# Modulation rows formed during the feed-forward instead of during the first mixer

**Trace summary.** One profiled execution on the slowest core, in us unless ns is written; L12 is line 12 of the kernel. 1 busy time (PEld: TensorE's weight loads), 2 busy tenths in 40 slices (PEclk: granted clock), 3 DMA queues, 4 the chain that ended last, 5 costly groups with the idle time before them and its releaser, 6 DMA issues. The chain is left out here.

```text
span 2399.5 us, 25420 instructions
## 1 busy us (share of the span) xinstructions
PE 2162.0 (90%) x9926; PEld 1250.5 (52%) x9926; DVE 872.5 (36%) x1710; ACT 439.2 (18%) x835; POOL 263.3 (11%) x508
## 2 busy tenths in 40 slices
PE   8999999999999998998887787799899988888786
PEld 4354448888877875463322232388554733222222
DVE  2255626666536449241111100463472411011114
ACT  2222411000002017111000000110482201000001
POOL 3122102000000002111111011000131111111110
PEclk9999999999999999999999899999999999999999
DMA  7558826222122114089999999811203699999997
GB/s 272 184 200 287 294 78 239 91 80 96 60 92 91 51 58 163 35 323 417 407 429 427 425 420 416 328 70 36 73 1 140 254 419 414 428 427 427 426 423 284
DMA packets 130470, 586.99 MB, mean 245 GB/s; under 512 B 18024, under 2 KB 29680, under 8 KB 105548
## 3 DMA queue, kind: packets, MB, share of 16 engines
q1 hardware_dynamic: 114912, 548.72, 57.2%
q0 software_dynamic: 14864, 36.76, 4.2%
q10 hardware_dynamic: 604, 0.27, 0.1%
HBM read 571.31 MB, written 30.65 MB: 251 GB/s over the span
## 5 line engine op out<-in xcount | busy, mean ns | idle before, releaser
L2522 PE MATMUL ps<-ring,arena 128*64 128x512 f32 x1920 | 454.6, 614 | 94.6 <-ACT arena L2571 51.9
L2522 PEld LDWEIGHTS ps<-ring,arena 128*64 128x64 f32 x1920 | 143.5, 141 | 375.2 <-issue 282.7
L2560 PE MATMUL ps<-ring,arena 128*64 128x512 f32 x928 | 230.6, 654 | 45.4 <-DMA ring<-in_expert_w_down 33.7
L2600 DVE TENSOR_TENSOR arena<-ps,arena 128x512 f32<-128x512 f32 x32 | 22.1, 692 | 518.4 <-PE ps L2522 518.4
L2560 PEld LDWEIGHTS ps<-ring,arena 128*64 128x64 f32 x928 | 77.3, 149 | 178.7 <-issue 163.3
L2605 DVE TENSOR_TENSOR arena<-ps,arena 128x1024 f32<-128x1024 f32 x30 | 36.7, 1225 | 308.2 <-PE ps L2560 308.2
L1183 PE MATMUL ps<-hT,ring 128*128 128x256 f32 x640 | 141.6, 379 | 0.0
L1183 PEld LDWEIGHTS ps<-hT,ring 128*128 128x128 f32 x640 | 121.5, 190 | 16.5
L2571 ACT ACTIVATE arena<-ps,mod 128x128 f32<-128x128 f32 x128 | 48.1, 456 | 331.0 <-PE ps L2512 331.0
L1183 PE MATMUL ps<-ring 128*128 128x256 f32 x480 | 106.9, 379 | 0.0
L1569 PE MATMUL ps<-ring 128*128 128x256 f32 x480 | 106.0, 379 | 0.0
(11 more groups left out here) (449 smaller groups left out, 3091.2 us busy)
## 6 DMA issues: line engine op xcount, KB each, us to landing
ring<-in_expert_w_gate SPq DMA_DIRECT2D x60, 2048.0 KB, 17.2
ring<-in_expert_w_up SPq DMA_DIRECT2D x58, 2048.0 KB, 17.6
ring<-in_expert_w_down SPq DMA_DIRECT2D x56, 2048.0 KB, 18.4
ring<-in_ada_w SPq DMA_DIRECT2D x24, 2048.0 KB, 10.9
ring<-in_diff_w_in SPq DMA_DIRECT2D x6, 2048.0 KB, 8.2
ring<-in_sb_w_in SPq DMA_DIRECT2D x6, 2048.0 KB, 16.5
ring<-in_ffn_w_gate SPq DMA_DIRECT2D x5, 2048.0 KB, 12.8
ring<-in_ffn_w_val SPq DMA_DIRECT2D x5, 2048.0 KB, 8.0
```

Source lines behind the costliest of these rows:

```text
L2522: mm = pe.matmul(k.ps[slots, 2 + kind, :], k.xT[:, c, slots], w[:, c, :], start=(c == 0), stop=(c == KD - 1))
L2560: mm = pe.matmul(k.ps[slots, 5 + half, :], k.hTt[:, c, slots], w[:, c, half * 512:(half + 1) * 512], start=(c == 0), stop=(c == KH - 1))
L2600: dve.tensor_tensor(k.hid[:, :], k.ps[:, 3, :], k.sg[:, :], ALU.mult).then_inc(m.hidden, 1)
```

**Old kernel.**

- time, median of 3 runs: 2403.36 us (2400.47 to 2404.11)
- span of the profiled execution: 2399.5 us
- PE busy: 2162.0 us (90%)
- DVE busy: 872.5 us (36%)
- ACT busy: 439.2 us (18%)
- POOL busy: 263.3 us (11%)
- DMA, mean over the span: 245 GB/s

**Reference program.**

```
mod[l] = silu(c) @ ada_w[l] + ada_b[l]        # c: 1024; ada_w[l]: 1024 x 6144; l = 0, 1
shift1, scale1, gate1, shift2, scale2, gate2 = split(mod[l], 6)
h = rms_norm(x, norm1_g[l]) * (1 + scale1) + shift1      # likewise norm 2
x = x + gate1 * attention(h)                             # likewise the experts, with gate2
```

**Patch.** The modulation leaves the first block. During the feed-forward, ring slot 3 is lent to it, in two halves of 1 MB: 48 loads of 256 columns each. ScalarE multiplies each of the eight row chunks by its entries of silu(c) in place, GpSimd folds eight chunks to one in three additions, and after every four loads (one of the twelve rows) TensorE sums over the partitions with matmuls against ones: ahead of the products in a group, behind them in a down step. SyncE issues the loads between those of the weights, two behind the first and then four behind each. ScalarE copies the sums out of PSUM and stores the row to DRAM. The weights of the feed-forward run through three slots instead of four.

```diff
@@ first_block_tensor
-        modulate(ada)
...
@@ the feed-forward
+MOD_ORDER = [(l, v) for l in range(2) for v in (0, 1, 3, 4, 2, 5)]
+MOD_PARTS = 4
+MOD_W = 256
+MOD_LOADS = MOD_PARTS * len(MOD_ORDER)
+MOD_SLOT = 3
+MOD_SUMMED = {2 * i + (5 if i < 8 else 4): i for i in range(len(MOD_ORDER))}
+MOD_SCALED = 2
...
+def mod_load(sp, k, h):
+    if h >= 2:
+        sp.wait_ge(k.s.mod_added, h - 1)
...
+    sp.dma_start(dst, rows_strided(k.ada_w[l])[:, :, c0:c0 + MOD_W]).then_inc(k.s.mod_loaded[h % 2], 16)
+
+def mod_sums_tensor(pe, k, step):
+    i = MOD_SUMMED[step]
...
+    pe.wait_ge(k.s.mod_added, MOD_PARTS * (i + 1))
+    cols = slice(HALF_T, HALF_T + MOD_W)
+    for g in range(MOD_PARTS):
+        mm = pe.matmul(k.ps[32 * g:32 * g + 32, mod_bank(step), cols], k.ones[:, 0:32], k.mod_acc[:, g, :], start=True, stop=True,
+                       skip_group_check=True)
+    mm.then_inc(k.s.mod_summed, 1)
+
+def mod_scaled_scalar(act, k, step):
+    for h in range(MOD_SCALED * max(step - 1, 0), min(MOD_SCALED * step, MOD_LOADS)):
+        act.wait_ge(k.s.mod_loaded[h % 2], 16 * (h // 2 + 1))
+        part = mod_buffer(k, h).rearrange("p (k n) -> p k n", k=KD)
+        for c in range(KD):
+            ins = act.activation(part[:, c, :], part[:, c, :], ACT.Copy, scale=k.cvec[:, c:c + 1])
+        ins.then_inc(k.s.mod_scaled, 1)
+
+def mod_row_scalar(act, k, step):
...
+    act.copy(k.mod_row, k.ps[:, mod_bank(step), HALF_T:HALF_T + MOD_W]).then_inc(k.s.mod_taken, 1)
+    act.wait_ge(k.s.mod_taken, i + 1)
+    for g in range(MOD_PARTS):
+        act.dma_start(k.mod_rows[l, v:v + 1, g * MOD_W:(g + 1) * MOD_W], k.mod_row[32 * g:32 * g + 1, :]).then_inc(k.s.row_out, 16)
+
+def mod_added_gpsimd(pool, k, ch, loads):
+    for h in loads:
+        i, g = divmod(h, MOD_PARTS)
+        part = mod_buffer(k, h)
+        pool.wait_ge(k.s.mod_scaled, h + 1)
+        for n in (4 * MOD_W, 2 * MOD_W):
+            ch.link(pool.tensor_tensor(part[:, 0:n], part[:, 0:n], part[:, n:2 * n], ALU.add))
+        if g == 0 and i:
+            pool.wait_ge(k.s.mod_summed, i)
+        pool.tensor_tensor(k.mod_acc[:, g, :], part[:, 0:MOD_W], part[:, MOD_W:2 * MOD_W], ALU.add).then_inc(k.s.mod_added, 1)
...
@@ ffn_tensor, group
+        if group in MOD_SUMMED:
+            mod_sums_tensor(pe, k, group)
         for n in PRODUCTS:
+            if n == 7 and group in MOD_SUMMED:
+                pe.wait_ge(s.mod_taken, MOD_SUMMED[group] + 1)
...
@@ ffn_scalar, group
         act.copy(k.first_product, k.ps[:, 4 * (group % 2) + 3, 0:HALF_T]).then_inc(s.ffn_first_out, 1)
+        mod_row_scalar(act, k, group)
+        mod_scaled_scalar(act, k, group)
...
@@ sync
                 k.stream1.load(sp, n)
+                for h in k.mod_loads_after.get(n, ()):
+                    mod_load(sp, k, h)
```

More of the change, by code:

```diff
@@ L258, in tokens @@
     return mm
-GATE_JOB, B_GATE_JOB, ADA_JOB = 23, 24, 32
-ADA_PIECES = 24
-JOBS_1 = ADA_JOB + ADA_PIECES
+GATE_JOB, B_GATE_JOB, JOBS_1 = 23, 24, 32
 FIRST_JOBS = (4, 5, 6, 7, 0, 1, 2, 3, 16, 17, 18)
 FIRST_BANKS = (0, 1, 0, 1, 0, 2, 3, 0, 2, 3, 0)
-FIRST_ADA = 4
-STEPS = ((19, 1), (20, 1), (21, 1), (22, 1), (8, 1), (9, 1), (10, 1), (11, 1), (12, 2), (13, 2), (14, 2), (15, 2))
+STEPS = (19, 20, 21, 22, 8, 9, 10, 11, 12, 13, 14, 15)
 STEP_UNITS = 3
@@ L279 @@
 A_NORM_STEP = 7
-ADA_BANK = 1
 def step_gates(n):
@@ L288, in job_order @@
 def job_order():
[L289 to L295, removed]
+    order = list(FIRST_JOBS)
+    for n, j in enumerate(STEPS):
+        order += [j, *step_gates(n)]
+    return order
 JOB_POSITION = {j: n for n, j in enumerate(job_order())}
@@ L303, in job_count @@
     return JOB_POSITION[j] + 1
-MAIN_JOBS = [j for j in job_order() if j < ADA_JOB]
-EMPTIED_ALL = len(MAIN_JOBS) + 1
+MAIN_JOBS = job_order()
+EMPTIED_ALL = len(MAIN_JOBS)
 def emptied(j):
@@ L496, in turn_outputs @@
             mm.then_inc(s.out_turned, 1)
[L498 to L509, removed]
     first = k.norms[0]
@@ L522, in first_block_tensor @@
             parameters_tensor(pe, k)
-    ada = 0
     for j in FIRST_JOBS[4:]:
         w_in_job(j)
-        if j in FIRST_JOBS[-FIRST_ADA:]:
-            modulate(ada)
-            ada += 1
     def gate(j):
@@ L544, in first_block_tensor @@
     todo = block_units()
-    for n, (j, pieces) in enumerate(STEPS):
+    for n, j in enumerate(STEPS):
         gates = step_gates(n)
@@ L548, in first_block_tensor @@
         unit(*todo.pop(0))
-        if pieces > 1:
-            modulate(ada)
-        ada += pieces - 1
         w_in_half(j, 1)
@@ L561, in first_block_tensor @@
     turn_outputs(s.A_normed)
-    for a in range(ada, ADA_PIECES):
-        unit(*todo.pop(0))
-        modulate(a)
     for u in todo:
@@ L660, in first_block_scalar @@
     act.activation(k.sp_e[:, :], k.sp_e[:, :], ACT.Exp, scale=-1.0).then_inc(s.par_act, 1)
-    act.wait_ge(s.lb_arg, 1)
+    act.wait_ge(s.par_vector, 1)
     act.activation(k.lb_e[:, :], k.lb_e[:, :], ACT.Exp).then_inc(s.par_act, 1)
-    act.wait_ge(s.cond_landed, 16)
+    act.wait_ge(s.rows_landed, 16 * (len(PARAM_ROWS) + 1))
     act.activation(k.cvec[:, :], k.cvec[:, :], ACT.Silu).then_inc(s.par_act, 1)
@@ L701, in first_block_scalar @@
     empty(18)
-    for n, (j, _) in enumerate(STEPS):
+    for n, j in enumerate(STEPS):
         preps_until(STEP_UNITS * (n + 1) if n + 1 < len(STEPS) else len(units))
@@ L723, in first_block_scalar @@
     roots((2, 3))
-    act.wait_ge(s.main_done, JOBS_1)
-    act.copy(k.part, k.ps[:, ADA_BANK, :]).then_inc(s.main_emptied, 1)
     head_norm(4, 1)
@@ L729, in first_block_scalar @@
         act.copy(k.oT[:, 6 + f, :], k.ps[:, 2 + f, :]).then_inc(s.C_emptied, 1)
-    act.wait_ge(s.main_emptied, EMPTIED_ALL)
-    for g in range(4):
-        act.dma_start(k.mod_parts[g, :].rearrange("(a n) -> a n", n=512), k.part[32 * g:32 * g + ADA_PIECES, :]).then_inc(s.row_out, 16)
 def first_block_vector(dve, k, ch):
@@ L741, in first_block_vector @@
     lb = k.cols_of("lower")
-    dve.tensor_tensor(k.lb_e[:, :], lb, lb, ALU.subtract).then_inc(s.lb_arg, 1)
+    dve.tensor_tensor(k.lb_e[:, :], lb, lb, ALU.subtract).then_inc(s.par_vector, 1)
     dve.wait_ge(s.par_act, 3)
@@ L750, in first_block_vector @@
     ch.link(dve.tensor_scalar(k.sp_x[:, :], k.sp_e[:, :], 2.0, None, ALU.add))
[L751 to L755, removed]
+    dve.reciprocal(k.sp_x[:, :], k.sp_x[:, :]).then_inc(s.par_vector, 1)
     for t in range(A_TILES):
@@ L1001, in softplus @@
         e, x, y, z = k.sp_e, k.sp_x, k.sp_y, k.sp_z
-        pool.wait_ge(s.sp_recip, 1)
+        pool.wait_ge(s.par_vector, 2)
         ch.link(pool.tensor_tensor(x[:, :], e[:, :], x[:, :], ALU.mult))
@@ L1014, in softplus @@
         pool.tensor_scalar(k.sp8n[:, :], y[:, :], -LRU_C, None, ALU.mult).then_inc(s.par_pool, 1)
-    pool.memset(k.cond[:, :, :], 0.0).then_inc(s.cond_clear, 1)
     softplus()
@@ L1044, in first_block_gpsimd @@
         pool.tensor_tensor(k.oT[:, 2 + t, :], k.xb[:, t, B_TAPS - 1:], k.gg[:, t, :], ALU.mult).then_inc(s.oT_pool, 1)
+    return ch
 HALF_T = T // 2
@@ L1063, with mod_bank, mod_buffer @@
 FIRST_HALF, LAST_HALF = slice(0, HALF_T), slice(HALF_T, T)
+MOD_ORDER = [(l, v) for l in range(2) for v in (0, 1, 3, 4, 2, 5)]
[5 more added lines that the diff above has]
+MOD_SCALED = 2
+MOD_STEPS = 4
+def mod_bank(step):
+    return 4 * (step % 2) + 2 if step < GROUPS_FFN else (7 if step < GROUPS_FFN + 4 else 6)
+def mod_buffer(k, h):
+    at = (h + 1) % 2 * KD * MOD_W
+    return k.ring[:, MOD_SLOT, at:at + KD * MOD_W]
@@ new lines, in mod_load @@
+def mod_load(sp, k, h):
+    if h >= 2:
+        sp.wait_ge(k.s.mod_added, h - 1)
+    elif h == 1:
+        sp.wait_ge(k.s.ffn_plain, 2)
+    l, v = MOD_ORDER[h // MOD_PARTS]
+    c0 = v * D + h % MOD_PARTS * MOD_W
+    dst = mod_buffer(k, h).rearrange("p (k n) -> p k n", k=KD)
+    sp.dma_start(dst, rows_strided(k.ada_w[l])[:, :, c0:c0 + MOD_W]).then_inc(k.s.mod_loaded[h % 2], 16)
+def mod_sums_tensor(pe, k, step):
+    i = MOD_SUMMED[step]
+    if step in (GROUPS_FFN + 2, GROUPS_FFN + 6):
+        pe.wait_ge(k.s.mod_taken, i)
+    pe.wait_ge(k.s.mod_added, MOD_PARTS * (i + 1))
[4 more added lines that the diff above has]
+    mm.then_inc(k.s.mod_summed, 1)
@@ new lines, in mod_scaled_scalar @@
+def mod_scaled_scalar(act, k, step):
[6 more added lines that the diff above has]
+def mod_row_scalar(act, k, step):
+    if step not in MOD_SUMMED:
+        return
+    i = MOD_SUMMED[step]
+    l, v = MOD_ORDER[i]
+    act.wait_ge(k.s.mod_summed, i + 1)
+    act.wait_ge(k.s.row_out, 16 * MOD_PARTS * i)
+    act.copy(k.mod_row, k.ps[:, mod_bank(step), HALF_T:HALF_T + MOD_W]).then_inc(k.s.mod_taken, 1)
+    act.wait_ge(k.s.mod_taken, i + 1)
+    for g in range(MOD_PARTS):
+        act.dma_start(k.mod_rows[l, v:v + 1, g * MOD_W:(g + 1) * MOD_W], k.mod_row[32 * g:32 * g + 1, :]).then_inc(k.s.row_out, 16)
@@ L1207, in ffn_tensor @@
                 pe.wait_ge(s.ffn_mult, PAIRED - 3)
+            if step == 4 and n == 1:
```

(113 more changed lines are left out.)

**Outcome.** Run time went up by 4.2%.

The kernel after takes 2503.97 us (2499.72 to 2504.49) against 2402.09 us before: 1.0415 times as long, 95% interval 1.0397 to 1.0432. It is slower by 102 us; 2388 us, a gain, had been forecast.

The account below looks back on a forecast made before the run. TensorE was taken to set the time, in the first block and the feed-forward: 2403.4 - 38 (modulation matmuls out) + 6 (sums) + 17 (waits for the side chain) = 2388 us, range 2364 to 2414 us.

Parts of the forecast that it names:

- 38 us were expected back: First block: taking out the modulation matmuls, which fill 47.0 us of TensorE's time up to 318 us, gives back 38 us.
- The 9 us that were allowed for new waits: First block: some waits for VectorE, ScalarE and GpSimd show without the filler, so 38 of 47.0 us come back.
- the 0.3 us that the prediction quoted: First block, up to 318 us: TensorE's matmul groups hardly wait, 0.3 us ahead of the small ones.
- fall behind by 31 us over 24 groups: Feed-forward: a buffer's round takes 13.3 us against 12.0 us a group, so the chain lags 31 us over 24 groups.
- 17 us shown as waits of TensorE: Feed-forward: of the chain's 31 us lag, slack absorbs 14 us and 17 us shows as TensorE waits.
- 13.3 us was counted: Side chain: a buffer's round of load, scaling (3.0 us) and folds takes 13.3 us.
- 6.2 and 4.1 had been assumed: Side chain: a 1 MB load takes about 6.2 us and the folds of a piece 4.1 us.
- 6 us forecast: Feed-forward: TensorE gains 12 sums of four matmuls, 0.5 us each, 6 us in all.
- The strongest way to slower: Feed-forward: handshakes, weight loads and VectorE's traffic stretch a round to 14.3 us; 41 us shows, 2412 us; slower had 0.23.

**Why the prediction was wrong.**

The main cause: the modulation's side chain (load a piece, scale it on ScalarE, fold it on GpSimd) does not run beside TensorE, it stops TensorE. In the feed-forward TensorE stood still for 90.3 us where it had had no idle time, 59.6 us of it for one instruction of the chain, ScalarE's copy of a summed row out of PSUM, and its matmuls ran 30.3 us slower. The prediction counted the chain as work that can only fall behind by its pace. In fact it is tied to TensorE by a ring of waits (TensorE's sum of a row, GpSimd's store, the next load, ScalarE's scalings, ScalarE's copy of that sum, TensorE again) and so by ScalarE's order, and its pace is too slow as well. The feed-forward grew from 338.4 to 466.4 us, while the time up to it shrank by only 27.8 us. Four edits that take away no work (two that cut the ring, a third buffer for the loads, one copy put ahead of two scalings) took the kernel from 2504.0 to 2412.2 us, 92 of the 102 us.

1. First block: right in direction, too large in size. Of the 47.0 us of modulation matmuls that left, 38 us were expected back; 27.8 us came. The 9 us that were allowed for new waits were about right: TensorE's idle time up to the feed-forward grew from 18.3 to 27.6 us, mostly for VectorE (the 0.3 us that the prediction quoted stood ahead of one group of matmuls, not of all). What had no term is that the matmuls that stayed took 311.9 us instead of 302.0; the granted clock was 0.74 from 240 to 280 us, and 0.50 from 250 to 260 us, behind a wait of 4.3 us, where it had been 1.00 before. The modulation had been filling time that TensorE otherwise spends waiting.

2. The step that failed: the side chain was said to fall behind by 31 us over 24 groups, with "17 us shown as waits of TensorE". Waits of 90.3 us and slower matmuls of 30.3 us showed. The prediction compared a buffer's round with a group, as if loads could run ahead freely. It did not follow the line in the diff by which GpSimd waits for TensorE's sum of the last row before it stores the first part of the next, since there is one accumulator. Nor did it see that ScalarE's copy of that row, which TensorE's product 7 needs, stands in ScalarE's order behind a scaling whose load needs that very store to free its buffer. Store, load, two scalings and copy took 16.6 us from a sum to TensorE's release, with some 9 us of products to cover them. Folding two parts of every other row into a second place took 46 us off; moving the sums one group earlier took 40 us off; both together took off no more than the first (2458.5 us), for then the pace is what limits (point 3).

3. The pace was too slow as well, and slower than forecast: for the round of a buffer (load, scale, fold) 13.3 us was counted, and 14.9 us measured with both cuts of the ring (load 6.7 us and fold 5.0 us, where 6.2 and 4.1 had been assumed). With these cuts, the sums of two rows came 29.9 us apart, where two groups of products need 24.2. A third buffer brought that to 25.9 us and the time from 2458.5 to 2428.9 us. Alone, with the ring left, the third buffer took 45 us off (2459.3 us). In the 20 groups of the feed-forward the two remedies (both cuts of the ring, and the third buffer) give 46 and 44 us apart and 74 us together, of the 94.8 us lost there: they overlap; that a third load already waiting also shortens the ring would explain it, but no run separates this.

4. The 8 steps of the down projection were counted only as more groups of the side chain (24 groups, where the feed-forward has 20), and they cost 33.2 us. Without a term was ScalarE's copy of the partial result, which VectorE and behind it TensorE wait for, and which stood behind two scalings that wait for loads. With the copy ahead of the two scalings of its step, 16.7 us came back (2428.9 to 2412.2 us). Of what is left in those steps, 9.9 us is one wait for VectorE's sums of the down projection's inputs. The trace of the 2412.2 us kernel shows VectorE late there: from 592 to 620 us it works without a pause and takes 27.4 us for what was 16.6 us of work before the change, its instructions lengthened beside GpSimd's additions. No run took this away, so it is read from the trace and not shown by an experiment.

5. The clock was not in the sum. TensorE's granted clock was 1.00 through the feed-forward before, and 0.90 in the groups and 0.89 in the down steps after, a mean over its levels of 2.4 and 1.2 GHz; it fell where the engine had stood for its 7 to 8 us waits (1.00 from 476 to 485 us, then a wait of 7.2 us, then 0.50 from 493 to 496 us). Records of the largest group of matmuls averaged 421 ns instead of 379. A third of the waits' price came on top of them in this way, and it went with them: 384 ns with the ring cut and the third buffer.

6. The sums over the partitions were sized nearly right: 6 us forecast, 7.7 us measured. The three slots for the weights instead of four had no term, and cost TensorE at most one wait of 3.5 us.

The strongest way to slower that was named (a round of 14.3 us, 2412 us in all) was the right kind of trouble for point 3 and missed points 2, 4 and 5. After all four edits the kernel is still 0.36% slower than before (interval 0.24 to 0.49%): the feed-forward keeps 37.6 us of the extra time, against the 28 us saved ahead of it.

**What to carry to other kernels.**

Work moved onto engines with idle time is not free because their busy shares allow it: write down, for each buffer and accumulator it uses, who must release it and what stands ahead of that release in the releasing engine's order, and look for a ring that returns to the bounding engine. If there is one, time it from the rows (here 16.6 us against 9 us of cover) before comparing throughputs; then compare the round of a buffer, divided by the number of buffers, with the period of the consumer (here 14.9 / 2 us for each load against 6 us). A copy that the bounding engine needs belongs ahead of side work in an in-order engine, never behind side work that waits for a load. And to waits of TensorE of several us add the slower matmuls behind them: here a third of the waits.

**What was unexpected of the hardware.**

VectorE's sums take longer beside GpSimd's additions, depending on where VectorE's operands lie. The three rows below are the line of VectorE's weight sums for the feed-forward that suffers most after the change (two operands in SBUF), the same line before, and a sum of the same size after the change with one operand in PSUM, from their own views (min/median/max ns):

```profile
L1158 DVE TENSOR_TENSOR ring<-ring x28: 691/1099/3143, 264.3 to 783.9; 128x512 f32<-128x512 f32 x28
```

```profile
L1116 DVE TENSOR_TENSOR ring<-ring x28: 691/692/693, 297.9 to 683.2; 128x512 f32<-128x512 f32 x28
```

```profile
L1361 DVE TENSOR_TENSOR arena<-arena,ps x20: 686/687/690, 350.1 to 674.4; 128x512 f32<-128x512 f32 x20
```

The first takes up to 3143 ns where it took 693 at most, the last never more than 690. In the feed-forward after the change 52 weight sums took over 800 ns, and every one of them overlapped a GpSimd addition; of the 38 that overlapped none, none did, though 31 of these ran beside ScalarE's scalings. The Trainium skill says in "SBUF — State Buffer", section "SBUF: two separate sides", that GpSimd shares one pair of ports with VectorE instructions that have two SBUF inputs, and that one of the two holds it for a whole instruction while the other stands; the traces agree: 3143 ns is about the 693 ns of the sum and the 2474 ns of one of GpSimd's longest additions.

It was a rival for the loss, and in the kernel after the change it did not decide it: TensorE's waits for these sums were 2.2 us there, and the sums stayed slow in the kernels that gained 40 to 92 us (the means of the four lines were 922 to 1607 ns after the change, and 1100 to 1328 ns at 2428.9 us). With the ring cut and the third buffer it comes to the fore: VectorE was busy for 235 of 262 us in the groups, where it had been for 156 of 242 us before the change, and TensorE waited for it for some 10 us (point 4 of the account above).
